# Rope ahead of the attention loop, a fourth score bank, an eighth modulation buffer and an earlier convolution

## The edit

All ten rope projections are computed in the projection stage, and the order there becomes lx, rope 0 to 4, k and v, gates of chunk 0, then lg and rope 5 to 9 in turn. The loop starts when all ten rope results are there; in it the scores take four banks (0, 1, 2, 5) and run three units ahead, and the transposed mix shares bank 4 with a product with V. An eighth modulation buffer is added, and blocks and their loads move a few steps. The lx projection and convolution of chunk c run at offsets -24 to -12 before the gates of chunk c. The bf16 copies of chunks 0 and 1 of the convolution go from GpSimd to ScalarE; the two exponentials of a chunk are placed in two steps; the rope scratch moves into the buffers of the exponentials; weights load in the new order.

```diff
-MOD_BUF = [0, 1, 2, 3, 4, 5, 6, 5, 6, 5, 6, 5]
+MOD_BUF = [0, 1, 2, 3, 4, 5, 6, 7, 5, 6, 7, 5]
-LRU_AT = {"gate0": 0, "gate1": 2, "gate2": 4, "gate3": 6, "a": 8, "a2": 9, "sqrt": 11, "ux": 12, "u": 14, "scan0": 16, "scan1": 18, "sum": 19,
-          "lx0": 1, "lx1": 5, "edges": 7, "conv0": 8, "tap0": 10, "tap1": 13, "tap2": 17, "xcb": 18}      # lx0..xcb: of chunk c + 1
+LRU_AT = {"lx0": -24, "lx1": -22, "edges": -21, "conv0": -20, "tap0": -18, "tap1": -16, "tap2": -14, "xcb": -12,
+          "gate0": 0, "gate1": 2, "gate2": 4, "gate3": 6, "a0": 7, "a1": 8, "a2": 9, "sqrt": 11, "ux": 12, "u": 14, "scan0": 16, "scan1": 18, "sum": 19}
-RP_AT = {1: 5, 3: 6, 5: 7, 7: 8, 9: 9}
-MOD_AT = {6: 4, 10: 5, 22: 6, 28: 7, 36: 8, 42: 9, 50: 10, 56: 11}
+MOD_AT = {2: 4, 4: 5, 20: 6, 26: 7, 34: 8, 40: 9, 48: 10, 54: 11}
-PRE = [("lx", n) for n in range(4)] + [("lg", m) for m in range(4)]
-for _m in range(4, 8):
-    PRE += [("gate", 2 * _m - 8), ("gate", 2 * _m - 7), ("lg", _m)]
-PRE += [("rp", j) for j in range(5)] + [("kv", t) for t in range(8)]
+PRE = [("lx", n) for n in range(4)] + [("rp", j) for j in range(5)] + [("kv", t) for t in range(8)] + [("gate", n) for n in range(8)]
+for _m in range(8):
+    PRE.append(("lg", _m))
+    if _m < 5:
+        PRE.append(("rp", 5 + _m))
+S_BANK = [0, 1, 2, 5]
...
         def pe_S(pe, k):
-            if k >= 3:
-                pe.wait_ge(p_ok, k - 2)
-            out = bank(k % 3).rearrange("p (c n) -> p c n", c=4)
+            if k >= 4:
+                pe.wait_ge(p_ok, k - 3)
+            out = bank(S_BANK[k % 4]).rearrange("p (c n) -> p c n", c=4)
...
         def pe_PV(pe, m, c):
+                if m >= 3 and g == 1:
+                    pe.wait_ge(mixc_ok, i)
         def pe_mixT(pe, i):
-            bb = bank(5).bitcast(BF16)
+            bb = bank(4).bitcast(BF16)
...
         def tensor_program(pe):
-            pe.wait_ge(rp_out, 5)
+            pe.wait_ge(rp_out, 10)
-                if t + 2 < NU:
-                    pe_S(pe, t + 2)
+                if t + 3 < NU:
+                    pe_S(pe, t + 3)
-                if t in RP_AT:
-                    pe_rp(pe, RP_AT[t])
...
         def scalar_program(act):
+            act_xcb(act, 0)
             for t in range(NTT):
                 ...                                  # copies of v and k
+            for r in range(4):
+                act_lru(act, 0, r)
+            act_xcb(act, 1)
+            for r in range(4, 7):
+                act_lru(act, 0, r)
+            for m in range(8):
+                ...                                  # Gelu of lg
+            act.wait_ge(rp_out, 10)
...
         def vector_program(dve):
             dve_edges(dve, 0)
+            dve_rope(dve, 0)
             for n in range(3):
                 dve_conv(dve, 0, n)
+            for j in range(1, 5):
+                dve_rope(dve, j)
             dve_edges(dve, 1)
             for n in range(3):
                 dve_conv(dve, 1, n)
-            dve.wait_ge(lg_mm, 8)
-            dve_rope(dve, 0)
+            dve_rope(dve, 5)
+            dve_rope(dve, 6)
             dve_lru(dve, 0, 4)
-            dve_rope(dve, 1)
-            dve_rope(dve, 2)
+            dve_rope(dve, 7)
+            dve_rope(dve, 8)
             dve_lru(dve, 0, 5)
-            dve_rope(dve, 3)
-            dve_rope(dve, 4)
+            dve_rope(dve, 9)
...
         def gpsimd_program(pool):
-            pool_xcb(pool, 0)
-            pool_xcb(pool, 1)
-            for j in range(5):
+            for j in range(10):
                 pool_rope(pool, j)
```

More of the change, by code:

```diff
@@ L33 @@
 NVEC2 = 136
-MOD_BUF = [0, 1, 2, 3, 4, 5, 6, 5, 6, 5, 6, 5]
-MODW_USE = [1, 1, 1, 1, 1, 1, 1, 2, 2, 3, 3, 4]
+MOD_BUF = [0, 1, 2, 3, 4, 5, 6, 7, 5, 6, 7, 5]
+MODW_USE = [1, 1, 1, 1, 1, 1, 1, 1, 2, 2, 2, 3]
 MB_IDX = {4: 0, 5: 1, 10: 2, 11: 3}
@@ L60 @@
 NSTEP = NU + 12
-LRU_AT = {"gate0": 0, "gate1": 2, "gate2": 4, "gate3": 6, "a": 8, "a2": 9, "sqrt": 11, "ux": 12, "u": 14, "scan0": 16, "scan1": 18, "sum": 19,
-          "lx0": 1, "lx1": 5, "edges": 7, "conv0": 8, "tap0": 10, "tap1": 13, "tap2": 17, "xcb": 18}
+LRU_AT = {"lx0": -24, "lx1": -22, "edges": -21, "conv0": -20, "tap0": -18, "tap1": -16, "tap2": -14, "xcb": -12,
+          "gate0": 0, "gate1": 2, "gate2": 4, "gate3": 6, "a0": 7, "a1": 8, "a2": 9, "sqrt": 11, "ux": 12, "u": 14, "scan0": 16, "scan1": 18, "sum": 19}
 STEPS = [[] for _ in range(NSTEP)]
[L65 to L71, removed]
-RP_AT = {1: 5, 3: 6, 5: 7, 7: 8, 9: 9}
-MOD_AT = {6: 4, 10: 5, 22: 6, 28: 7, 36: 8, 42: 9, 50: 10, 56: 11}
-PRE = [("lx", n) for n in range(4)] + [("lg", m) for m in range(4)]
-for _m in range(4, 8):
-    PRE += [("gate", 2 * _m - 8), ("gate", 2 * _m - 7), ("lg", _m)]
-PRE += [("rp", j) for j in range(5)] + [("kv", t) for t in range(8)]
+for _what, _off in LRU_AT.items():
+    for _c in range(1 if _off >= 0 else 2, 4):
+        STEPS[20 * (_c - 1) + 4 + _off].append((_what, _c))
+MOD_AT = {2: 4, 4: 5, 20: 6, 26: 7, 34: 8, 40: 9, 48: 10, 54: 11}
[4 more added lines that the diff above has]
+        PRE.append(("rp", 5 + _m))
 GEN = []
@@ L87 @@
             GEN.append(("lx", 2 * _c + int(_what[2])))
-    if _t in RP_AT:
-        GEN.append(("rp", RP_AT[_t]))
     if _t in MOD_AT:
         GEN.append(("mod", MOD_AT[_t]))
+S_BANK = [0, 1, 2, 5]
 BANK = {use: k % 8 for k, use in enumerate(PRE)}
@@ L205, in build @@
         KVS = [carve(XB, 48320 + 1024 * t, 1024, F32) for t in range(8)]
-        RPC = [carve(XA, 8192 + 4096 * i, 2048, F32) for i in range(2)] + [carve(XA, 28672, 2048, F32)]
-        RPS = [carve(XA, 10240 + 4096 * i, 2048, F32) for i in range(2)] + [carve(XA, 30720, 2048, F32)]
+        RPC = [carve(XB, 56512 + 4096 * i, 2048, F32) for i in range(2)] + [carve(XA, 28672, 2048, F32)]
+        RPS = [carve(XB, 58560 + 4096 * i, 2048, F32) for i in range(2)] + [carve(XA, 30720, 2048, F32)]
         PT = [carve(XB, 56512 + 1024 * i, 1024, BF16) for i in range(8)] + [carve(XA, 59904 + 1024 * i, 1024, BF16) for i in range(2)]
@@ L213, in build @@
         STG23 = STG[:, 2:4, :].bitcast(BF16).rearrange("p a n -> p (a n)")
-        MODW = [carve(XB, i * 8192, 8192, BF16) for i in range(4)] + [RDH[0], A32, A48]
+        MODW = [carve(XB, i * 8192, 8192, BF16) for i in range(4)] + [RDH[0], A32, A48, carve(XB, 48320, 8192, BF16)]
         hT = RC
@@ L237, in build @@
         d_masks, d_gatew, d_wkv, d_wq, d_wlx, d_wlg, d_wout, d_cv, d_ck = (sem(n) for n in ("d_masks", "d_gatew", "d_wkv", "d_wq", "d_wlx", "d_wlg", "d_wout", "d_cv", "d_ck"))
-        d_modw, d_gb, d_mbr = sems("d_modw", 7), sem("d_gb"), sems("d_mbr", 2)
+        d_modw, d_gb, d_mbr = sems("d_modw", 8), sem("d_gb"), sems("d_mbr", 2)
         d_xa, d_kvo, d_xe, d_x1s = sems("d_xa", 2), sem("d_kvo"), sems("d_xe", 2), sems("d_x1s", 8)
@@ L361, in pe_PV @@
         def pe_PV(pe, m, c):
-            g = m % 2
+            i, g = m // 2, m % 2
             if c == 0:
@@ L374, in pe_mixT @@
             pe.wait_ge(mixa_ok, 2 * i + 2)
-            if i >= 1:
-                pe.wait_ge(mixc_ok, i)
-            bb = bank(5).bitcast(BF16)
+            bb = bank(4).bitcast(BF16)
             for c in range(4):
@@ L421, in tensor_program @@
                 pe_lx(pe, n // 2, n % 2)
[L422 to L428, removed]
             pe.wait_ge(d_wkv, 16)
@@ L437, in tensor_program @@
                 ins.then_inc(kv_mm, 1)
+            pe.wait_ge(d_gatew, 16)
+            for r in range(4):
+                pe_gates(pe, 0, r)
+            pe.wait_ge(d_wlg, 16)
+            for m in range(8):
+                pe_lg(pe, m)
+                if m < 5:
+                    pe_rp(pe, 5 + m)
             pe.wait_ge(d_ident, 16)
@@ L447, in tensor_program @@
             pe.wait_ge(vones_ok, 1)
-            pe_S(pe, 0)
-            pe_S(pe, 1)
+            for k in range(3):
+                pe_S(pe, k)
             for t in range(NSTEP):
[L451 to L454, removed]
-                if t + 2 < NU:
-                    pe_S(pe, t + 2)
+                if t + 3 < NU:
+                    pe_S(pe, t + 3)
                 for what, c in STEPS[t]:
@@ L533, in act_exp @@
                 act.wait_ge(pv_ok, 4 * (UNITS[k - NPT][0] + 1))
-            act.activation(out=PT[k % NPT], in_=bank(k % 3), func=AF.Exp, scale=0.125, bias=vcol(V_CTXB) if ctx else 0.0).then_inc(p_ok, 1)
+            act.activation(out=PT[k % NPT], in_=bank(S_BANK[k % 4]), func=AF.Exp, scale=0.125, bias=vcol(V_CTXB) if ctx else 0.0).then_inc(p_ok, 1)
         def act_mixc(act, i):
             act.wait_ge(mixt_ok, i + 1)
-            act.activation(out=mixT[:, 0:4, i * 128:(i + 1) * 128], in_=bank(5).bitcast(BF16)[:, 0:512].rearrange("p (c n) -> p c n", c=4), func=AF.Copy).then_inc(mixc_ok, 1)
+            act.activation(out=mixT[:, 0:4, i * 128:(i + 1) * 128], in_=bank(4).bitcast(BF16)[:, 0:512].rearrange("p (c n) -> p c n", c=4), func=AF.Copy).then_inc(mixc_ok, 1)
         def act_lxcp(act, c, th):
@@ L544, in act_lxcp, with act_xcb @@
```

(58 more changed lines are left out.)

## The computation

```
mods = silu(c) @ mod_w + mod_b                       # 12 blocks of 512 columns
h    = rmsnorm(x) * (1 + scale1) + shift1
q, k, v, lx, lg = split(h @ w_in)                    # 512, 128, 128, 512, 512
attn = windowed_attention(rope(q), rope(k), v, cached k and v, sink)
xc   = conv4(lx);  r, i = sigmoid(block_diag(xc))    # two directions
a    = exp(c * r * log_sigmoid(lam));  u = sqrt(1 - a*a) * i * xc
lru  = (scan_forward(a, u) + scan_backward(a, u)) * gelu(lg)
x    = x + gate1 * rmsnorm([attn, lru] @ w_out)
x    = x + gate2 * rmsnorm(relu(h2 @ w_up)**2 @ w_down)
outputs: x, new k, new v, last recurrence states
```

## The kernel as it stood

| What | Value |
|---|---|
| Time, median of 3 runs | 534.73 us (533.93 to 535.28) |
| The profiled execution: its own time | 535.83 us |
| The profiled execution: span of the slowest core (core 2) | 534.3 us |
| Busy share of the span: TensorE, VectorE, ScalarE, GpSimd | 79%, 40%, 40%, 16% |
| Chain that ended last, by engine | TensorE 65%, VectorE 10%, DMA 9%, issue 7%, ScalarE 4%, GpSimd 4% |

### One profiled run, no edit

One profiled execution on the slowest core, in us unless ns is written; L12 is line 12 of the kernel. 1 busy time (PEld: TensorE's weight loads), 2 busy tenths in 40 slices (PEclk: granted clock), 3 DMA queues, 4 the chain that ended last, 5 costly groups with the idle time before them and its releaser, 6 DMA issues.

```text
span 534.3 us, 6781 instructions; the slowest of 8 cores (526.9 to 534.3 us)
## 1 busy us (share of the span) xinstructions
PE 423.0 (79%) x2280; PEld 202.7 (38%) x2315; DVE 213.4 (40%) x302; ACT 213.9 (40%) x399; POOL 84.8 (16%) x78
## 2 busy tenths in 40 slices
PE   0311799568866778787985699999999899999994
PEld 0311644413322433333443264444444344444441
DVE  0310474953492492761663554444344011111111
ACT  3800558424775857852664443333333011111111
POOL 0420042864615113030001000100000000000000
PEclk9955799969956855855998799999999999999998
DMA  7999999200199983727691950099970222211110
GB/s 195 284 159 174 172 184 169 80 1 1 20 161 163 202 205 69 120 50 218 110 297 47 168 107 2 0 156 163 168 145 1 80 79 80 77 71 68 66 74 39
DMA packets 13953, 61.76 MB, mean 116 GB/s; under 512 B 2368, under 2 KB 4960, under 8 KB 9312
## 3 DMA queue, kind: packets, MB, share of 16 engines
q0 software_dynamic: 5728, 35.88, 40.6%
q1 hardware_dynamic: 8192, 25.45, 14.1%
HBM read 87.75 MB, written 9.45 MB: 182 GB/s over the span
## 4 chain that ended last, share of the span: by engine, by line
PE 65%; DVE 10%; DMA 9%; issue 7%; ACT 4%; POOL 4%; SPq 0%; DVEq 0%; ACTq 0%; POOLq 0%
PE ps L510 21%; PE ps L525 21%; PE ps L319 8%; DMA XB<-mod_w_p 6%; PE ps L388 4%; DMA RF<-x_p 3%; PE ps L355 3%; PE ps L370 2%; PE ps L400 2%; POOL XA L903 1%; PE ps L347 1%; DVE XB L770 1%; PE ps L275 1%; PE ps L314 1%; DVE XA L854 1%
## 5 line engine op out<-in xcount | busy, mean ns | idle before, releaser
L525 PE MATMUL ps<-XB,XA 128*128 128x512 bf16 x501 | 110.1, 380 | 2.5 <-DVE XA L871 1.9
L525 PEld LDWEIGHTS ps<-XB,XA 128*128 128x128 bf16 x512 | 50.0, 98 | 62.6 <-issue 2.4
L871 DVE TENSOR_TENSOR XA<-STG 128x512 bf16<-128x512 f32 x64 | 44.1, 692 | 65.3 <-ACT STG L667 65.3
L667 ACT ACTIVATE STG<-ps 128x512 f32<-128x512 f32 x64 | 38.2, 597 | 75.8 <-PE ps L510 73.8
L355 PE MATMUL ps<-XA,XB 64*128 64x512 bf16 x76 | 38.6, 515 | 23.1 <-ACT XB L534 13.2
L510 PE MATMUL ps<-RC,RD 128*128 128x512 bf16 x252 | 55.4, 380 | 0.2
L319 PE MATMUL ps<-RC,XA 128*128 128x512 bf16 x203 | 49.4, 398 | 2.0 <-DVE RC L808 1.4
L677 ACT ACTIVATE STG<-ps 128x1024 bf16<-128x1024 f32 x8 | 8.2, 1023 | 100.0 <-PE ps L525 100.0
L881 DVE SCALAR_TENSOR_TENSOR STG<-ps,stat,RF 128x1024 f32<-128x1024 f32 x8 | 10.3, 1284 | 94.7 <-ACT stat L681 94.7
L510 PEld LDWEIGHTS ps<-RC,RD 128*128 128x128 bf16 x256 | 25.0, 98 | 30.2
L510 PE MATMUL ps<-RC,XA 128*128 128x512 bf16 x125 | 29.8, 396 | 6.6 <-DVE RC L787 6.3
(11 more groups left out here) (159 smaller groups left out, 546.5 us busy)
## 6 DMA issues: line engine op xcount, KB each, us to landing
XB<-w_down_p POOLq DMA_DIRECT2D x8, 1024.0 KB, 22.1
XA<-mod_w_p POOLq DMA_DIRECT2D x7, 1024.0 KB, 12.3
XB<-mod_w_p POOLq DMA_DIRECT2D x4, 1024.0 KB, 21.1
RD<-w_up_p POOLq DMA_DIRECT2D x4, 1024.0 KB, 16.8
STG<-x_scratch SPq DMA_DIRECT2D x8, 512.0 KB, 3.2
y<-STG SPq DMA_DIRECT2D x8, 512.0 KB, 2.6
STG<-x_p SPq DMA_DIRECT2D x1, 2048.0 KB, 11.0
RF<-x_p SPq DMA_DIRECT2D x1, 2048.0 KB, 16.8
```

Source lines behind the costliest of these rows:

```text
L525: ins = pe.matmul(PS[t % 4][:, hf * 512:(hf + 1) * 512], lhsT=actT[:, c, t * 128:(t + 1) * 128], rhs=wdn[:, c, hf * 512:(hf + 1) * 512], s ...
L667: act.activation(out=RL[n % 4], in_=bank(n % 4 if n < 12 else n % 8), func=AF.Relu).then_inc(f_relu, 1)
L871: dve.tensor_tensor(out=actT[:, c, th * 512:th * 512 + 512], in0=rl, in1=rl, op=ALU.mult).then_inc(f_act, 1)
```

## Measured

New time over old: 0.9913, so faster.

The changed kernel takes 530.12 us, the median of 4 runs (529.07 to 530.8), against 534.73 before: ratio 0.9913, 95% interval 0.9889 to 0.9937. It is faster, by 4.6 us where 11.7 were forecast, and 530.1 lies in the range. The two profiled executions took 535.83 and 529.46 us, so their traces show 6.4 us of difference. The slowest core of the changed kernel is core 5. One execution of the run without the root's table (589.38 us) and one of the kernel before, timed beside the experiments (599.51 us), fell into a slower state of the chip and are left out.

The account below looks back on a forecast made before the run. The prediction took waits between in-order engines, neither busy TensorE nor DMA, to bound the kernel around the change. Its terms, +4 - 12 - 4 = -12 us, gave 523 us, range 511 to 536.

Parts of the forecast that it names:

- The later start: Ahead of the attention loop: five rope projections moved there partly fill TensorE's idle time, so the loop starts 4 us later.
- the start 12 us later: Ahead of the loop: ScalarE's order stalls shared banks, projections slip 12 us, first steps take 44 us; 538 us; slower: chance 0.16.
- The first 24 steps: Loop start to chunk 2's gates, 52.5 us before: TensorE loses 20 us of work and waits, of which 12 are gained.
- a wait for a bf16 copy: Loop's first 24 steps: TensorE's 3.1 us wait for the convolution's bf16 copy goes, counted within the 20 us.
- TensorE's wait for the rope sum: Booked in the loop's first 24 steps: a wait of 8.6 us goes, counted within the 20 us.
- Steps 24 to 44: Loop from chunk 2's to chunk 3's gates: convolution no longer directly ahead of the gates, plus fourth score bank, give 4 us.
- The fall of the clock: Loop's first 24 steps: without the dense projections the granted clock falls below 0.80, returning some of the 20 us.
- The last steps and all behind the loop: Last 44 steps, short matmuls at low clock, 49 us, and everything behind the loop, where TensorE is dense: left unchanged.

## Review

### Why the forecast had the side right and the size wrong

The main cause of the outcome is a pair. Taking five rope projections out of the attention loop cuts TensorE's work there by 10.0 us (107.3 to 97.2 on the slowest cores), and the earlier convolution keeps most of that from turning into waits of the gates: in the middle of the eight cores TensorE's idle time in the loop is 28.3 us before, 31.0 with both and 36.2 with the convolution left in its old steps. The loop starts 3.2 us later on the slowest cores, which leaves 6.4 us between the two profiled executions and 4.6 us between the medians. Each half alone gives little or nothing: with rope moved and the convolution left in its old steps the kernel took 536.78 us (1.0033 of the kernel before, 1.0012 to 1.0055), with the convolution moved and rope left in the loop 533.37 us (0.9964, 0.9942 to 0.9986); both runs have the fourth bank. Both together give 0.9913 (0.9889 to 0.9937). Added up, the halves alone would give about 0.9997. The fourth bank gives nothing that shows: with three banks the ratio is 0.9894 (0.9864 to 0.9925). Rope's half holds the eighth modulation buffer, the moved modulation blocks and the copies that went to ScalarE too; no run took them apart from it. That the work which left is rope's is read from the trace: in the chain of the kernel before the five projections stand in the loop with 3.19, 1.74 and 1.85 us and half of two pieces of 3.57 us, 10.4 us in all.

**The later start, forecast at 4 us, was right.** The last rope sum ended at 113.7 us instead of 110.5; over the eight cores the loop's start moved by 3.5 us in the middle (111.0 to 114.5). That TensorE waited there for rope for most of the 19 us before holds just so: it was idle for 10.1 us of them, all for rope. ScalarE's queue held TensorE ahead of the loop for only 2.9 us, 1.8 for a Gelu and 1.1 for a tanh; the start 12 us later, which was the forecast's way to a slower kernel, did not come.

**The first 24 steps, forecast at 12 us, were the step that failed.** They gave 3.8 (52.5 to 48.7) on the slowest cores and 5.5 in the middle of the eight (51.4 to 45.9, from the first score). The forecast counted 20 us of gain there, 8.7 of rope's work, 3.1 of a wait for a bf16 copy, and 8.6 of TensorE's wait for the rope sum, and took 12. That last wait ended at 111.27 us, at the first score: but for 0.8 us it lay ahead of the 52.5 us from which it was taken (which begin at 110.5), in the start of the loop, which the forecast priced by itself. A wait is listed with the instruction that ends it, so a window that begins at this instruction shows idle time from before the window. Without it the same sum holds 8.7 + 3.1 = 11.8 us, before anything that returns. And more returned than was thought: in these steps the scores' waits for exponentials rose from 4.7 to 9.9 us.

**A second omission in the same stretch.** The earlier convolution moves the two lx projections of chunk 3 from steps 25 and 29 to steps 20 and 22, into the first 24. In the chain after they stand with 2.54 and 1.74 us. Moved back to the second stretch, they leave about 8 us of gain in the first and 2 in the second; nothing of the total changes by it. The run with the convolution put back, where they stand in their old steps, agrees for the first stretch: 7.6 us less than before in the middle of the cores (51.4 to 43.9).

**Steps 24 to 44, forecast at 4 us, gave 6.4** (36.9 to 30.5), of which 4.3 are those two projections, which had left it. That the convolution must not stand directly ahead of the gates was right: with it put back, these steps took 41.5 us in the middle of the cores (36.9 before); VectorE's first scan (2.35 us) and a bf16 copy of 2.84 us on GpSimd came ahead of chunk 3's gates, and TensorE waited 3.8 us for that copy and 7.4 us for both.

**The fall of the clock, from which part of the give-back was taken, was small**: 0.79 to 0.75 over the first stretch on the profiled cores, and 0.70 in the whole loop both before and after. What gave time back was ScalarE: scores waited 21.2 us for exponentials in the loop where it had been 14.4. The forecast opened with the view that waits, and not TensorE's work, bind the kernel around the change; but TensorE's idle time in the loop stayed at 30.5 and 30.9 us, so what was won there is the work that left and no wait.

**The last steps and all behind the loop, left alone in the forecast, stayed**: 49.1 and 49.6 us, then 285.3 and 285.4.

**The spread of the cores goes with the clock.** The changed loop took 124.0 to 129.6 us on the eight cores: 124.0 on the two whose granted clock over the loop was 0.73, 128.3 to 129.6 on the three with 0.68. Core 3 and core 5 differ at the start of the loop, in the same instructions; here are 10 us from there in windows, core 3 and then core 5 (length, busy us and count of each engine, granted clock, DMA share, GB/s):

```profile
114.00:124.00 10.00, 8.37 (x35) 3.01 (x35) 5.48 (x6) 4.74 (x9) 4.41 (x2) 1.00 0.01 2
```

```profile
114.00:124.00 10.00, 8.72 (x20) 2.33 (x21) 4.89 (x4) 2.95 (x6) 4.54 (x3) 0.54 0.00 0
```

At the upper level, 2.4 GHz, core 3 ran 35 matmuls in that time; core 5, nearly all of it at 1.2 GHz, ran 20 and reached the first gates 13.4 us after its first score instead of 9.3. Its span was the longest, 527.9 us against 524.1, and the slowest core is the metric. Why the clock was granted to one and not to the other is open.

What stays open is the split of the 31 idle us. Replacing the root by an exponential, which takes six table loads of 1.28 us out of ScalarE's loop, shortened the loop by 5.3 us, but the time moved only to 528.49 us (0.9890, 0.9852 to 0.9928), which cannot be told from the changed kernel: behind the loop that run took 3.3 us more, of which 1.2 us were a wait of TensorE behind a table load of 1.28 us that the changed kernel has in the loop. With two unused matmuls per score unit the clock over the loop was 0.91 to 0.98, and the time (530.76 us, 0.9882) was no better than with three banks and without them (529.51 us, 0.9894).

### What to carry to other kernels

Before a wait is booked as a gain of a stretch, look up the moment at which it ends: the wait that ends with a stretch's first instruction belongs to the stretch ahead of it. In a loop where in-order engines wait for each other, work that leaves one engine is only won if the next wait behind it leaves too; here moving one of two parts gave 0.4% or cost 0.3%, and both gave 0.9%. Busy and idle time of the bounding engine over the whole loop, taken from one window before and one after, tell whether work or waiting was won.

### What the runs showed of the hardware

- One unused 128x512 matmul ahead of each score made the loop 133.6 us long in the middle of the cores (124.0 with none), two made it 129.0: two were faster than one, and the granted clock over core 3's loop was 0.69 with none, 0.77 with one and 0.98 with two.
- The same program's loop differed by 5.6 us between the cores of one execution (124.0 to 129.6), and on the two cores compared the difference began with the clock that was granted in the loop's first 10 us (1.00 and 0.54).
- A bf16 copy of 128x1024 on GpSimd took 1.04 us with VectorE idle (at 138.2 us in the changed kernel) and 2.84 us beside a scan on VectorE (at 198.6 us with the convolution put back). The Trainium skill, "GPSIMD Engine Reference", section "Specifications", has GpSimd's SBUF interfaces shared with VectorE and names contention with VectorE's instructions of two SBUF inputs, which the scan has; these two rows agree.
- A table load of ScalarE took 1.28 us, and the next instruction followed at once (exponential to 144.45, load from 144.47, root from 145.76 us in the changed kernel).
